# Other banks for the last row transposes, a new order on ScalarE, VectorE and GpSimd around the first feed-forward chunk, and three smaller moves further on

## The chip, the cores and the metric

One Trainium2 chip, all 8 cores, one launch. Every core runs the same program on its own share of the work and talks to no other. The metric is the device time of the slowest core in microseconds. The profile shows the slowest core of one execution, core 6.

## What is computed

One step of a two-layer decoder trunk (d = 1024, feed-forward width 2816), for 1024 prompt tokens, 16 meta tokens and 8 new tokens of each of 8 running sequences. Layer 0 mixes by pooling, layer 1 by latent attention; a dense gated feed-forward block follows each.

```python
hp = concat(meta_tokens, x_prompt)            # 1040 rows
# layer 0
mix = pool_mixer(x)                           # trailing means over 2, 4, 8, 16 rows, a linear map per group
x = LN(ALPHA * x + mix)
x = LN(ALPHA * x + (silu(x @ w_gate) * (x @ w_up)) @ w_down)
# layer 1
q_lat, q_pe, rows = mla_project(x)            # rms_norm(x @ w_dq) -> queries; x @ w_dkv -> latent rows and rotary keys
mix = mla_out(attention(q_lat, q_pe, rows))   # rows of one sequence come from a paged cache
x = LN(ALPHA * x + mix)
x = LN(ALPHA * x + swiglu(x))
```

Layer 0 is needed for all rows by every core, since all rows become keys, so each core computes it whole; of layer 1 a core computes its own 128 prompt rows and 8 new rows.

## The kernel before

The program is written engine by engine: five instruction lists (SP for loads, PE = TensorE, ACT = ScalarE, DVE = VectorE, POOL = GpSimd), each run strictly in the order written, held together by counting semaphores (`wait_ge`, `then_inc`). Nothing is planned at run time: where an instruction waits, all that stands behind it on its engine waits too.

**Rows and pieces.** The 1048 rows are eight tiles of 128 (`t` = 0 to 7) and one tail tile of 24 (`TAILSLOT`). For the feed-forward block of layer 0 they form two pieces: piece 0 is tiles 0 to 3, piece 1 tiles 4 to 7 and the tail. Matmul operands are split in a high part, rounded to the matmul's format, and a low part, the remainder, and each product takes three matmuls (lines 500 to 502). ACT makes high parts by a copy, DVE and POOL low parts by a subtraction.

**Up to the first feed-forward chunk.** A loop over the tiles does the pooling windows (PE, PSUM banks 0 to 3), the group maps (`mix`, banks 4 and 5), the addition to the row (DVE, counted in `mixed`), the row statistics (DVE), the scaling (ACT) and gain and bias (POOL, counted in `gained`; the tail's by DVE, `gained_dve`). Three tiles behind, `turn0(k)` transposes the finished tile `TURN_ORDER[k]` on PE, always into banks 6 and 7; `high0(k)` on ACT and `low0(k)` on DVE read it out (`high_t`, `low_t`), and `stash(k)` on ACT copies a raw part that is needed later (`stashed`). The next `turn0` waits for that `stash`. The last three, `turn0(6)` to `turn0(8)`, stand between the four product groups of piece 0 (`first_gate_up(0)`, in the order of banks 0, 3, 1, 2), and `turn0(8)` ahead of `first_gate_up(1)`. The order on DVE and ACT is laid out by hand to follow that.

**The feed-forward block of layer 0.** Its width is cut into 22 chunks of 128 (`NF`). Chunk 0 is computed plainly; from chunk 1 on the gate and up products use a scheme with fewer multiplications, for which sums of row parts must be there: `pair_sums(p)` on DVE (four additions in a chain), their high parts by ACT (`twin_high`, `t1_high`, `t3_high`) and low parts (`twins_low` on POOL, `t1_low`, `t3_low` on DVE). The weights get the like: `second_sums` and `second_sum_up` on DVE, copies on ACT, subtractions on POOL (`gu_high`, `gu_low`). For each piece, gate is passed through SiLU (ACT: `silu_own`, `silu_other`), multiplied with up (DVE: `first_columns` in chunk 0, `hidden` later), split (ACT `hidden_high`, POOL `half_low`), and `down(n, p)` on PE multiplies it with the down weights (`split_down` on ACT and `down_low` on POOL split these); `add_down` on DVE adds the result to the rows, and frees the PSUM bank for the second next `down`. PE's order is gate and up of piece 0, the previous chunk's `down` for the rows of piece 1, gate and up of piece 1, `down` for the rows of piece 0.

**The last chunk.** The key weights of layer 1 (`WKA`, `WKB`) are prepared there: `bias_row(c)` on DVE accumulates eight bias rows, then ACT multiplies the eight slices by a gain (line 1323), makes the high parts (`WKH`), and POOL the low parts. `bias_row(3)` to `(5)` stand ahead of the five `add_down(20, 4..8)`.

**Layer 1.** `latent_rows(i)`, `turn_keys(i)` and the query's latents alternate on PE; on DVE a loop over rounds `s` does for each tile the statistics, the low parts, the norms and the key parts (`keys_low`), and in round 12 the query norm (a reciprocal of `RQ`, four multiplications, counted in `q_norm`). After the attention, `column_norm(k)` normalises by columns, before (k = 0) and after (k = 1) the last feed-forward block: in three groups of columns (3, 3 and 2) DVE forms the residual `YT`, ACT squares it, DVE adds the squares of groups 0 and 1, and PE's `variance(k)` sums over the partitions, group 0 (the added squares) first, then group 2; ACT takes the root, DVE the reciprocal. `YG` is the residual times the gain, the operand of the first gate and up products.

Of the kernel before, what the change touches and what calls it, by code (L numbers as in the profile page):

```python
# [14 lines left out]
F32 = mybir.dt.float32  # L15
# [9 lines left out]
P = 128  # L25
# [54 lines left out]
TURN_ORDER = (0, 1, 2, 3, 4, 5, 6, TAILSLOT, 7)  # L80
LN1_ORDER = (0, TAILSLOT) + tuple(range(1, NPROMPT))
# [36 lines left out]
def hybrid_trunk(nc, a):  # L118
    ctx = ExitStack()
    with ctx:  # L120
# [376 lines left out]
        def _(pe):  # L497
# [71 lines left out]
            def turn0(k):  # L569
# [8 lines left out]
                if k >= 1:  # L578
                    pe.wait_ge(low_t, k)
                    pe.wait_ge(stashed, k)  # L580
                transposes(6, t, rows(t)).then_inc(turned, 1)
# [20 lines left out]
            def first_gate_up(p):  # L602

                for bank, w, half, low, step, count in ((0, (WA11, WA12), 0, 1, 3, 6), (3, (WS1, WA22), 0, 2, 1, 6),
                                                        (1, (WA11, WA12), 1, 1, 3, 8), (2, (WS1, WA22), 1, 2, 2, 8)):
                    if p == 0:
                        pe.wait_ge(low_t, 4)
                        pe.wait_ge(gu_low, 2 * low)
                    else:
                        pe.wait_ge(low_t, NT - 1 + half)  # L610
                        pe.wait_ge(combined, count)
# [493 lines left out]
        def _(act):  # L1105
# [25 lines left out]
            def high0(k):  # L1131
                t = TURN_ORDER[k]
                act.wait_ge(turned, k + 1)
                if t == TAILSLOT:
                    own, other, at = chunked(6, HALFTAIL), chunked(6, TAIL)[:, :, HALFTAIL:TAIL], slice(2 * P, WIDTH[1])
# [4 lines left out]
                copy(XH[t // 4][:, DC * half:DC * half + DC, piece_cols(t)], chunked(6, P)).then_inc(high_t, 1)  # L1140

            def stash(k):
# [3 lines left out]
                if t == TAILSLOT:  # L1146
                    own, other, at = chunked(6, HALFTAIL), chunked(6, TAIL)[:, :, HALFTAIL:TAIL], slice(2 * P, WIDTH[1])
# [4 lines left out]
                p, at, src = t // 4, piece_cols(t), chunked(6, P)  # L1152
# [116 lines left out]
            for t in range(NT + LAG0):  # L1269
                if 1 <= t <= NT and t - 1 not in VECTOR_NORMS:  # L1270
                    normalise(t - 1, t - 1)
                if t < NT:
# [3 lines left out]
                if LAG0 <= t < NT:  # L1276
# [6 lines left out]
            high0(NT - 3)  # L1283
            stash(NT - 3)
            silu_own(0, 0)
# [25 lines left out]
            for n in range(1, NF):  # L1311
# [5 lines left out]
                if n == NF - 1:  # L1317

                    act.wait_ge(wk_in, 32)
# [1097 lines left out]
```

## Time and profile before

| | |
|---|---|
| median of 3 runs (lowest, highest) | 1149.53 us (1149.01, 1150.05) |
| the profiled execution's own time | 1148.44 us |
| its span on core 6, the slowest | 1146.6 us (cores: 1141.5 to 1146.6) |
| around the span | 1.8 us |
| busy: PE, weight load, DVE, ACT, POOL | 1112.2 (97%), 1026.7 (90%), 659.2, 322.0, 371.8 us |
| mean granted TensorE clock, core 6 | 0.981 of full speed |

Times in a view count from the start of the span. A row of a timeline gives the start, the duration, the engine, the line of the kernel, the operation, what it writes and reads with the shapes, and in square brackets the time that the engine sat idle before it and whose work ended that. The duration of an instruction includes time that it stood still after it had started.

### The profile page before, as it was taken

Reading aid. Unit: us, or ns where it says so; the run is one execution under the profiler, and the core shown is the slowest. Engines: PE = TensorE matmul, PEld = TensorE weight load, DVE = VectorE, ACT = ScalarE, POOL = GpSimd, SP = SyncE. Lnnn points to the kernel's source line nnn. Section 1 sums busy time; section 2 is a strip of 40 time slices with the busy share of each in tenths; the row PEclk is TensorE's granted clock in tenths of the full one; section 3 lists DMA queues with packets and bytes.
Section 4 is the critical chain, followed back from the end, with each engine's and each line's share of the span. In section 5 each row is a group of like instructions: output and inputs, shape, how many; then the busy total and the mean of one; then the engine's idle time right before and its main releaser. Section 6 shows DMA issues by size and latency. Waiting matters only on the chain.

```text
span 1146.6 us, 19436 instructions; the slowest of 8 cores (1141.5 to 1146.6 us)
## 1 busy us (share of the span) xinstructions
PE 1112.2 (97%) x7825; PEld 1026.7 (90%) x7825; DVE 659.2 (57%) x1228; ACT 322.0 (28%) x675; POOL 371.8 (32%) x302
## 2 busy tenths in 40 slices
PE   8986999999999999999999999999999999999997
PEld 7976899999999999999999999998799978999997
DVE  2668565666555655665566556656765555274344
ACT  2554122222212222222122222223365533220001
POOL 0775334444334344433334444333723000000000
PEclk9998999999999999999999999999999999988999
DMA  9220111111111111111111111111710500599710
GB/s 259 57 68 1 56 56 49 44 38 38 56 56 56 56 43 51 31 45 56 57 55 56 41 52 28 48 56 63 234 62 11 182 3 1 173 332 347 285 76 21
DMA packets 21326, 94.49 MB, mean 82 GB/s; under 512 B 4012, under 2 KB 5204, under 8 KB 17780
## 3 DMA queue, kind: packets, MB, share of 16 engines
q1 hardware_dynamic: 20852, 91.93, 24.8%
q0 software_dynamic: 384, 1.31, 0.4%
q8 instruction: 62, 1.02, 0.4%
q14 instruction: 28, 0.23, 0.1%
HBM read 92.48 MB, written 0.87 MB: 81 GB/s over the span
## 4 chain that ended last, share of the span: by engine, by line
PE 89%; DVE 7%; ACT 2%; issue 1%; DMA 1%; SPq 0%; DVEq 0%; ACTq 0%
PE ps L500 23%; PE ps L502 22%; PE ps L501 22%; PE ps L1065 7%; PE ps L1076 3%; PE ps L565 1%; PE ps L987 1%; PE ps L678 1%; DMA PW<-pool_w 1%; DVE BNS L1556 1%; DVE XL L1604 1%; PE ps L923 1%; ACT XH L1109 1%; PE ps L507 1%; PE ps L802 1%
## 5 line engine op out<-in xcount | busy, mean ns | idle before, releaser
L500 PE MATMUL ps<-XH,WGH 128*128 128x256 f32 (+1 forms) x1282 | 365.9, 285 | 2.8 <-ACT C L1109 2.8
L501 PE MATMUL ps<-XL,WGH 128*128 128x256 f32 (+1 forms) x1282 | 364.7, 284 | 0.0
L502 PE MATMUL ps<-XH,WGL 128*128 128x256 f32 (+1 forms) x1282 | 364.6, 284 | 0.0
L500 PEld LDWEIGHTS ps<-XH,WGH 128*128 128x128 f32 x1282 | 243.7, 190 | 4.7 <-ACT C L1109 3.0
L501 PEld LDWEIGHTS ps<-XL,WGH 128*128 128x128 f32 x1282 | 244.0, 190 | 1.6
L502 PEld LDWEIGHTS ps<-XH,WGL 128*128 128x128 f32 x1282 | 243.9, 190 | 0.0
L1764 DVE SCALAR_TENSOR_TENSOR XR<-XR,ps 128x512 f32<-128x512 f32 x352 | 231.8, 685 | 1.7 <-PE ps L502 0.6
L500 PE MATMUL ps<-WDH,HH 128*128 128x512 f32 x352 | 142.2, 404 | 12.2 <-issue 5.8
L502 PE MATMUL ps<-WDH,HL 128*128 128x512 f32 x352 | 138.5, 393 | 0.0
L501 PE MATMUL ps<-WDL,HH 128*128 128x512 f32 x352 | 138.3, 393 | 0.0
L1716 DVE TENSOR_TENSOR U<-C,ps 128x256 f32<-128x256 f32 (+1 forms) x42 | 17.9, 427 | 167.4 <-PE ps L502 167.4
L2149 POOL TENSOR_TENSOR WGL<-WGF,WGH 128x768 fp32r<-128x768 f32 x40 | 73.5, 1861 | 84.7 <-ACT WGH L1109 84.7
L500 PEld LDWEIGHTS ps<-WDH,HH 128*128 128x128 f32 x352 | 66.9, 190 | 35.6 <-issue 14.6
L2186 POOL TENSOR_TENSOR WDL<-RAWD,WDH 128x1024 fp32r<-128x1024 f32 x22 | 53.4, 2429 | 136.6 <-ACT WDH L1109 136.6
L2192 POOL TENSOR_TENSOR HL<-U,HH 128x256 fp32r<-128x256 f32 x44 | 33.3, 758 | 197.0 <-ACT HH L1109 197.0
L1065 PE MATMUL ps<-XQ,RING 128*128 128x136 f32 x672 | 87.6, 292 | 0.0
L1065 PEld LDWEIGHTS ps<-XQ,RING 128*128 128x128 f32 x672 | 85.7, 203 | 0.0
L2149 POOL TENSOR_TENSOR WGL<-RAWG,WGH 128x640 fp32r<-128x640 f32 (+1 forms) x61 | 84.0, 1393 | 0.0
L502 PEld LDWEIGHTS ps<-WDH,HL 128*128 128x128 f32 x352 | 66.8, 190 | 14.7
L501 PEld LDWEIGHTS ps<-WDL,HH 128*128 128x128 f32 x352 | 67.0, 190 | 12.4
L1109 ACT ACTIVATE C<-ps 128x256 f32<-128x256 f32 (+1 forms) x42 | 16.3, 388 | 205.5 <-PE ps L502 205.5
L1109 ACT ACTIVATE WGH<-WGF 128x1152 fp32r<-128x1152 f32 (+1 forms) x42 | 35.2, 838 | 96.2 <-DVE WGF L1643 96.2
(298 smaller groups left out, 1604.7 us busy)
## 6 DMA issues: line engine op xcount, KB each, us to landing
RING<-w_ffn SPq DMA_DIRECT2D x22, 1536.0 KB, 14.2
RAWG<-w_gate_up SPq DMA_DIRECT2D x44, 512.0 KB, 5.8
RAWD<-w_down SPq DMA_DIRECT2D x22, 512.0 KB, 3.7
XR<-x_tiles SPq DMA_DIRECT2D x8, 512.0 KB, 13.0
WO<-w_o SPq DMA_DIRECT2D x8, 512.0 KB, 11.6
WDQ<-w_dq SPq DMA_DIRECT2D x1, 2048.0 KB, 10.4
WUQN<-w_uq_nope SPq DMA_DIRECT2D x1, 2048.0 KB, 18.6
PW<-pool_w SPq DMA_DIRECT2D x4, 256.0 KB, 11.1
```

What stands on the lines that cost most here:

```text
L500: pe.matmul(out, w[0], x[0], start=start, stop=False, skip_group_check=resumed)
L501: pe.matmul(out, w[0], x[1], start=False, stop=False, skip_group_check=resumed)
L502: return pe.matmul(out, w[1], x[0], start=False, stop=stop, skip_group_check=resumed)
L507: ins = pe.transpose(ps[:, b + c // 4, (c % 4) * P:(c % 4) * P + r], XR[0:r, t, c * P:(c + 1) * P], IDF[0:r, 0:r])
L1065: ins = pe.matmul(ps[:, 2 * m + n % 2, 0:NQ], w[:, DC * m + c, :], XQ2[:, c, :], start=(c == 0), stop=(c == DC - 1))
L1076: ins = pe.matmul(ps[:, 4 + b, at:at + NQ], w[:, 2 * DC + o, :], H1[:, n % 2, :], start=(n == 0 and at == 0), stop=False)
L1109: return act.activation(out, in_, ACT.Copy, scale=scale)
L1716: dve.tensor_tensor(U2[:, 0:w], C1[:, 0:w], ps[:, 2, 0:w], ALU.add).then_inc(combined, 1)
L1764: dve.scalar_tensor_tensor(XR[:, t, ds], XR[:, t, ds], ALPHA if n == 0 else 1.0, ps[:, b + half, :], ALU.mult, ALU.add).then_inc(added, 1)
L2149: pool.tensor_tensor(WGL[:, lo:hi, :], raw, WGH[:, lo:hi, :].bitcast(F32), ALU.subtract).then_inc(gu_low, 1)
L2186: pool.tensor_tensor(WDL[:], RAWD[:], WDH[:].bitcast(F32), ALU.subtract).then_inc(dn_low, 1)
L2192: pool.tensor_tensor(HL[:, part, :], raw[:, 0:2 * P].rearrange("p (k n) -> p k n", n=P), HH[:, part, :].bitcast(F32), ALU.subtract).then_i ...
```

## The change

`turn0(4)` goes to banks 0 and 1, `turn0(6)` and `turn0(8)` to banks 4 and 5; each transpose waits only for the last user of its own bank (`TURN_FREE`; `mixed` for `turn0(6)`), and the first product group, in bank 0, for the stash of tile 4. ACT and DVE take some of the tiles' `high0` and `low0` earlier in their lists. Behind the tile loop the lists of ACT, DVE and POOL are put in another order; the low parts of the first twins go from POOL to DVE. In the last chunk the `bias_row`s follow the `add_down`s, and the scaling of the key weights follows `split_down`, in two halves around `silu_own`; the copy of `MKEYS` follows `norm1(0)`. The query norm's reciprocal goes from round 12 to the middle of round 11. In `column_norm` the gain multiplication of each group follows its residual, the sum of squares follows the third residual, and `variance` takes group 2 first. The readers of the transposes (`high0`, `stash`, `low0`) take the bank from `TURN_BANK`, which is left out below.

```diff
TURN_ORDER = (0, 1, 2, 3, 4, 5, 6, TAILSLOT, 7)
+TURN_BANK = (6, 6, 6, 6, 0, 6, 4, 6, 4)
+TURN_FREE = (0, 1, 2, 3, 0, 4, 0, 6, 7)
 LN1_ORDER = (0, TAILSLOT) + tuple(range(1, NPROMPT))
...
                     pe.wait_ge(gained, 2 * norms(t))
-                if k >= 1:
-                    pe.wait_ge(low_t, k)
-                    pe.wait_ge(stashed, k)
-                transposes(6, t, rows(t)).then_inc(turned, 1)
+                if TURN_FREE[k]:
+                    pe.wait_ge(low_t, TURN_FREE[k])
+                    pe.wait_ge(stashed, TURN_FREE[k])
+                if k == 6:
+                    pe.wait_ge(mixed, NT)
+                transposes(TURN_BANK[k], t, rows(t)).then_inc(turned, 1)
...
                         pe.wait_ge(gu_low, 2 * low)
+                        if bank == 0:
+                            pe.wait_ge(stashed, 5)
                     else:
...
-                for g in (0, 2):
+                for g in (2, 0):
                     lo, n = GROUPS[g]
-                    pe.wait_ge(*((squared_sum, k + 1) if g == 0 else (squared, 3 * k + 3)))
+                    if g == 2:
+                        pe.wait_ge(squared, 3 * k + 3)
+                    else:
+                        pe.wait_ge(squared_sum, k + 1)
                     for c in range(lo, lo + n):
-                        ins = pe.matmul(ps[:, VAR_BANK[k], 0:NQ], ONES[:], SQR[:, c, :], start=(c == 0), stop=(c == DC - 1))
+                        ins = pe.matmul(ps[:, VAR_BANK[k], 0:NQ], ONES[:], SQR[:, c, :], start=(c == 6), stop=(c == 2))
                 ins.then_inc(ln_var, 1)
...
+                p, at, src = t // 4, piece_cols(t), chunked(TURN_BANK[k], P)
                 if t % 2 == 0:
...
                     normalise(t - 1, t - 1)
+                if NT - 2 <= t < NT:
+                    high0(t - LAG0)
                 if t < NT:
...
                     pool_copy(t + 2)
-                if LAG0 <= t < NT:
+                if LAG0 <= t < NT - 2:
                     high0(t - LAG0)
...
             high0(NT - 3)
+            silu_own(0, 0)
             stash(NT - 3)
-            silu_own(0, 0)
             high0(NT - 2)
...
             silu_other(0, 0)
+            high0(NT - 1)
+            split_down(0)
+            twin_high(0)
+            stash(NT - 1)
             hidden_high(0, 0, 1)
-            high0(NT - 1)
-            stash(NT - 1)
-            twin_high(0)
             t1_high(0)
-            silu_own(0, 1)
             act.wait_ge(summed, 4)
             copy(WGH[:, WS3:WSLOTS, :], WGF[:, WS3:WSLOTS, :]).then_inc(gu_high, 2)
+            silu_own(0, 1)
             t3_high(0)
-            split_down(0)
             hidden_high(0, 1, 0)
...
                 hidden_high(n, 0, 1)
-                if n == NF - 1:
-
-                    act.wait_ge(wk_in, 32)
-                    act.wait_ge(bk_tmp, DC)
-                    for c in range(DC):
-                        w = WKA[:, c, :] if c < 2 * KS else WKB[:, c - 2 * KS, :]
-                        act.activation(w, w, ACT.Copy, scale=G1T[:, c:c + 1]).then_inc(late_ready, 1)
                 copy_first(n, 1)
...
                 if n == NF - 1:
+                    act.wait_ge(wk_in, 32)
+                    act.wait_ge(bk_tmp, DC)
+                    for part in (range(4), range(4, DC)):
+                        for c in part:
+                            w = WKA[:, c, :] if c < 2 * KS else WKB[:, c - 2 * KS, :]
+                            act.activation(w, w, ACT.Copy, scale=G1T[:, c:c + 1]).then_inc(late_ready, 1)
+                        if part[0] == 0:
+                            silu_own(n, 1)
                     act.wait_ge(late_ready, DC)
...
                     copy(WKH[:, 0:2 * KS, :], WKA[:]).then_inc(wk_high, 1)
+                    silu_other(n, 1)
                     copy(WKH[:, 2 * KS:DC, :], WKB[:]).then_inc(wk_high, 1)
-                    silu_own(n, 1)
-                    silu_other(n, 1)
                     hidden_high(n, 1, 0)
...
                 hidden_high(n, 1, 1)
-            act.wait_ge(mask_in, 32)
-            act.wait_ge(hid_low, 4 * NF)
-            act.wait_ge(hid_tail, 2 * NF)
-            copy(MKEYS[ROPE:P], MSTAGE[ROPE:P]).then_inc(late_ready, 1)
...
             norm1(0)
+            act.wait_ge(mask_in, 32)
+            act.wait_ge(hid_low, 4 * NF)
+            act.wait_ge(hid_tail, 2 * NF)
+            copy(MKEYS[ROPE:P], MSTAGE[ROPE:P]).then_inc(late_ready, 1)
             std1(1)
...
                 dve.tensor_tensor(t4, t4, t2, ALU.subtract).then_inc(paired, 1)
+
+            def twins_low_dve(p):
+
+                dve.wait_ge(pair_high, 3 * p + 1)
+                dve.tensor_tensor(XL[p][:, XT2:XSLOTS, :], XF[p][:, XT2:XSLOTS, :], XH[p][:, XT2:XSLOTS, :].bitcast(F32),
+                                  ALU.subtract).then_inc(twin_low, 1)
...
                     statistics(t, t, r)
+                    if t == NT - 1:
+                        low0(t - LAG0)
                     if t in VECTOR_NORMS:
...
                     pool_halo(t + 2)
-                if LAG0 <= t < NT:
+                if LAG0 <= t < NT - 1:
                     low0(t - LAG0)
...
             first_columns(0, 0)
+            pair_sums(0)
+            low0(NT - 1)
             first_columns(0, 1)
-            low0(NT - 1)
-            pair_sums(0)
             second_sums()
+            twins_low_dve(0)
             t1_low(0)
-            t3_low(0)
             first_columns(1, 0)
             pair_sums(1)
+            t3_low(0)
             first_columns(1, 1)
...
                     hidden(n, 0)
+                    for p in range(4, NT):
+                        add_down(n - 1, p)
                     if n == NF - 1:
...
                             bias_row(c)
-                    for p in range(4, NT):
-                        add_down(n - 1, p)
                 if n >= 1:
...
-                    dve.wait_ge(q_cp, 5)
-                    dve.reciprocal(RQ[:], RQ[:]).then_inc(q_norm, 1)
                     dve.wait_ge(q_norm, 1)
...
                         step(s - lag)
+                    if s == 11 and lag == 5:
+                        dve.wait_ge(q_cp, 5)
+                        dve.reciprocal(RQ[:], RQ[:]).then_inc(q_norm, 1)
                 if s == NT:
...
                 dve.wait_ge(skip_centred, k + 1)
+                if k == 0:
+                    dve.tensor_copy(YG[:, :, NQ:NQ + 1], B2T[:].unsqueeze(2)).then_inc(rescaled, 1)
                 for g, (lo, n) in enumerate(GROUPS):
...
                                              ).then_inc(residual, 1)
-                    if g == 1:
+                    if g == 2:
                         dve.wait_ge(squared, 3 * k + 2)
                         dve.tensor_tensor(SQR[:, 0:3], SQR[:, 0:3], SQR[:, 3:6], ALU.add).then_inc(squared_sum, 1)
-                if k == 0:
-                    dve.tensor_copy(YG[:, :, NQ:NQ + 1], B2T[:].unsqueeze(2)).then_inc(rescaled, 1)
-                for g, (lo, n) in enumerate(GROUPS):
                     dve.wait_ge(residual, 3 * k + g + 1)
-                    dve.tensor_tensor(YG[:, lo:lo + n, 0:NQ], YT[:, lo:lo + n], gain[:, lo:lo + n].unsqueeze(2).broadcast_to(
-                        [P, n, NQ]), ALU.mult).then_inc(rescaled, 1)
+                    dve.tensor_tensor(YG[:, part, 0:NQ], YT[:, part], gain[:, part].unsqueeze(2).broadcast_to([P, n, NQ]),
+                                      ALU.mult).then_inc(rescaled, 1)
                 dve.wait_ge(ln_sd, k + 1)
...
-            hidden_low(0, 0)
-            twins_low(0)
+            half_low(0, 0, 0)
+            down_low(0)
+            half_low(0, 0, 1)
             pool.wait_ge(gu_high, 6)
...
                                ).then_inc(gu_low, 2)
-            down_low(0)
             pool.wait_ge(gu_high, 7)
```

## Rows read from the trace of the kernel before

**Rows 1.** Timeline of PE, 62 to 122 us, the instructions behind a wait.

```profile
63.90 1.07 PE L507 MATMUL ps<-IDF,XR 128*128 128x128 f32 x8 [0.83 <-ACT XF L1109]
69.37 1.06 PE L507 MATMUL ps<-IDF,XR 128*128 128x128 f32 x8 [0.84 <-ACT XF L1109]
...
75.29 1.06 PE L507 MATMUL ps<-IDF,XR 128*128 128x128 f32 x8 [1.99 <-ACT XF L1109]
79.74 0.64 PE L507 MATMUL ps<-IDF,XR 24*128 24x24 f32 x8 [0.52 <-ACT XF L1109]
...
104.91 0.76 PE L500 MATMUL ps<-WDH,HH 128*128 128x512 f32 x1 [5.82 <-issue]
...
112.68 0.79 PE L500 MATMUL ps<-WDH,HH 128*128 128x512 f32 x1 [2.98 <-DVE XR L1764]
121.61 0.38 PE L500 MATMUL ps<-XH,WGH 128*128 128x256 f32 x1 [2.79 <-ACT C L1109]
```

**Rows 2.** PE's waits over the span: line, releaser, us in total, times, longest.

```profile
PE ps L500 <- DVE T L1754: 1.6, 1, 1.6
PE ps L1044 <- DVE SQR L2074: 1.4, 2, 0.9
PE ps L742 <- DVE KTL L1877: 1.3, 1, 1.3
```

**Rows 3.** Timeline of POOL, 71 to 104 us.

```profile
72.00 2.52 POOL L2160 TENSOR_TENSOR WGL<-RAWG,WGH 128x640 fp32r<-128x640 f32 x1
...
77.96 2.37 POOL L2144 TENSOR_TENSOR XR<-XR,GB 128x1024 f32<-128x1024 f32 x1
...
94.97 3.51 POOL L2166 TENSOR_TENSOR XL<-XF,XH 128x1536 fp32r<-128x1536 f32 x1 [6.86 <-ACT XH L1109]
...
101.74 3.06 POOL L2186 TENSOR_TENSOR WDL<-RAWD,WDH 128x1024 fp32r<-128x1024 f32 x1
```

**Rows 4.** Timeline of DVE, 88 to 112 us.

```profile
88.30 1.23 DVE L1604 TENSOR_TENSOR XL<-ps,XH 128x1024 fp32r<-128x1024 f32 x1 [1.46 <-ACT XH L1109]
89.45 0.95 DVE L1612 TENSOR_TENSOR XF<-XF,XE 128x768 f32<-128x768 f32 x1
...
95.66 3.64 DVE L1623 TENSOR_TENSOR XL<-XE,XH 128x768 fp32r<-128x768 f32 x1 [0.56 <-ACT XH L1109]
...
102.86 2.79 DVE L1612 TENSOR_TENSOR XF<-XF,XE 128x804 f32<-128x804 f32 x1
...
111.48 0.55 DVE L1699 TENSOR_TENSOR WGF<-RAWG 128x384 f32<-128x384 f32 x1
```

**Rows 5.** Stretches: us, busy (count) of PE, PEld, DVE, ACT, POOL; granted clock, DMA.

```profile
88.30:111.50 23.20, 15.59 (x100) 14.09 (x98) 21.38 (x17) 7.96 (x12) 14.36 (x5) 0.85 0.00 1
104.90:109.50 4.60, 4.59 (x12) 3.49 (x12) 4.53 (x3) 0.00 (x0) 4.43 (x2) 0.58 0.01 4
```

**Rows 6.** DMA issues of the page: KB each, median us to landing.

```profile
RAWD<-w_down SPq DMA_DIRECT2D x22, 512.0 KB, 3.7
XR<-x_tiles SPq DMA_DIRECT2D x8, 512.0 KB, 13.0
```

**Rows 7.** Timeline of DVE, 789 to 793 us.

```profile
789.72 2.37 DVE L1775 SCALAR_TENSOR_TENSOR BKV<-WKA,B1T,BKV 128x320 f32<-128x320 f32 x3
```

**Rows 8.** Timeline of all engines, 875 to 877 us.

```profile
875.81 0.49 ACT L1109 ACTIVATE KTH<-ps 128x384 fp32r<-128x384 f32 x1 [1.50 <-PE ps L742]
...
876.34 0.56 DVE L1877 TENSOR_TENSOR KTL<-ps,KTH 128x384 fp32r<-128x384 f32 x1
```

**Rows 9.** Timeline of all engines, 1002 to 1005 us.

```profile
1002.82 0.58 DVE L2074 TENSOR_TENSOR SQR<-SQR 128x408 f32<-128x408 f32 x1 [0.61 <-ACT SQR L1526]
...
1003.32 0.43 DVE L2070 SCALAR_TENSOR_TENSOR YT<-XQ,ps 128x272 f32<-128x272 f32 x1
...
1003.46 1.54 PE L1044 MATMUL ps<-SQR,ONES 128*128 128x136 f32 x10 [0.48 <-DVE SQR L2074]
...
1003.79 0.43 ACT L1526 ACTIVATE SQR<-YT 128x272 f32<-128x272 f32 x1 [1.00 <-DVE YT L2070]
```

More of the change, by code:

```diff
@@ L1134, in high0 @@
                 if t == TAILSLOT:
-                    own, other, at = chunked(6, HALFTAIL), chunked(6, TAIL)[:, :, HALFTAIL:TAIL], slice(2 * P, WIDTH[1])
+                    own, other, at = chunked(TURN_BANK[k], HALFTAIL), chunked(TURN_BANK[k], TAIL)[:, :, HALFTAIL:TAIL], slice(2 * P, WIDTH[1])
                     copy(XH1[:, 0:DC, at], own)
@@ L1139, in high0 @@
                 half = t % 2
-                copy(XH[t // 4][:, DC * half:DC * half + DC, piece_cols(t)], chunked(6, P)).then_inc(high_t, 1)
+                copy(XH[t // 4][:, DC * half:DC * half + DC, piece_cols(t)], chunked(TURN_BANK[k], P)).then_inc(high_t, 1)
             def stash(k):
@@ L1146, in stash @@
                 if t == TAILSLOT:
-                    own, other, at = chunked(6, HALFTAIL), chunked(6, TAIL)[:, :, HALFTAIL:TAIL], slice(2 * P, WIDTH[1])
+                    own, other, at = chunked(TURN_BANK[k], HALFTAIL), chunked(TURN_BANK[k], TAIL)[:, :, HALFTAIL:TAIL], slice(2 * P, WIDTH[1])
                     copy(XF[1][:, XT2:XSLOTS, at], own[:, 0:2 * KS])
@@ L1151, in stash @@
                     return
-                p, at, src = t // 4, piece_cols(t), chunked(6, P)
+                p, at, src = t // 4, piece_cols(t), chunked(TURN_BANK[k], P)
                 if t % 2 == 0:
@@ L1316, in _ @@
                 hidden_high(n, 0, 1)
+                copy_first(n, 1)
+                split_down(n)
                 if n == NF - 1:
@@ L1320, in _ @@
                     act.wait_ge(bk_tmp, DC)
-                    for c in range(DC):
-                        w = WKA[:, c, :] if c < 2 * KS else WKB[:, c - 2 * KS, :]
-                        act.activation(w, w, ACT.Copy, scale=G1T[:, c:c + 1]).then_inc(late_ready, 1)
-                copy_first(n, 1)
-                split_down(n)
-                if n == NF - 1:
+                    for part in (range(4), range(4, DC)):
[4 more added lines that the diff above has]
+                            silu_own(n, 1)
                     act.wait_ge(late_ready, DC)
@@ L1597, in low0 @@
                 if t == TAILSLOT:
-                    own, other, at = chunked(6, HALFTAIL), chunked(6, TAIL)[:, :, HALFTAIL:TAIL], slice(2 * P, WIDTH[1])
+                    own, other, at = chunked(TURN_BANK[k], HALFTAIL), chunked(TURN_BANK[k], TAIL)[:, :, HALFTAIL:TAIL], slice(2 * P, WIDTH[1])
                     dve.tensor_tensor(XL1[:, 0:DC, at], own, XH1[:, 0:DC, at].bitcast(F32), ALU.subtract)
@@ L1603, in low0 @@
                 x, at, slots = t // 4, piece_cols(t), slice(DC * (t % 2), DC * (t % 2) + DC)
-                dve.tensor_tensor(XL[x][:, slots, at], chunked(6, P), XH[x][:, slots, at].bitcast(F32), ALU.subtract
+                dve.tensor_tensor(XL[x][:, slots, at], chunked(TURN_BANK[k], P), XH[x][:, slots, at].bitcast(F32), ALU.subtract
                                   ).then_inc(low_t, 1)
```

## The prediction

> **What bounds the kernel now.** First the page's busy shares: PE is busy for 1112.2 of 1146.6 us, so a change of order can only win where PE stands still. Then PE's waits and its timeline. In the first 122 us PE stands seven times behind other engines, 0.83, 0.84, 1.99, 0.52, 5.82, 2.98 and 2.79 us [rows 1], 15.8 us in sum. Later there is one stand of 1.6 us for the tail's addition T, 1.3 us for KTL, and 1.4 us in two parts (0.5 and 0.9) for the added squares [rows 2]. Between them PE runs through the 22 chunks without a gap, so what PE is early at 121.61 it is still early at the end. Third, what the first stands wait for: the lists of DVE and POOL [rows 3, 4] and a view of their busy time [rows 5].
>
> The reader is to see this in them: a DVE subtraction of 768 elements started at 95.66 and took 3.64 us, where an addition of the same size at 89.45 took 0.95 [rows 4]. POOL's subtraction that had begun at 94.97 ended at 98.48 [rows 3]; the DVE instruction ended 0.82 us later. At 102.86 again: 2.79 us, ended 0.85 us behind POOL's, which ran from 101.74 to 104.80. So a DVE instruction with two operands in SBUF stands until POOL's is over. DVE instructions that read one operand from PSUM, as low0 at 88.30 with 1.23 us [rows 4], show no such stand. From 88.3 to 111.5 DVE is busy for 21.38 us [rows 5]; its clean work there is 1.23 (low0) + 3.8 (four additions at 0.95) + 1.65 (three weight sums at 0.55) + 1.9 (t1_low, t3_low) + 0.85 (two products, estimated at half of low0's length) + 3.9 (four additions of 804 elements) = 13.3 us. The other 9.9 us of the 23.2 are standstill or waits, against five POOL instructions of about 11.6 us (14.36 shown less what they stood for DVE in turn). That is 0.85 us of loss for each us of POOL.
>
> **The change, part by part.**
>
> *The turns.* turn0(4) and turn0(5) stood for the stash of the tile before them; with a bank of its own the first has no such wait, and the second waits for an earlier stash. The tile's map behind turn0(4) may then wait a little for the row addition that frees its banks; of these 1.67 us I count none, since POOL sets the time next: turn0(6) at 75.29 loses its 1.99 us, but the product group behind it needs POOL's subtraction of 72.00, which ends at 74.52 [rows 3] and is not moved: PE stands there instead. The group starts at about 74.6 where it started some 0.9 us behind 75.29, so 1.6 us are kept. The tail's 0.52 goes as well, since its stash is then long past: 2.1, taken as 2.2 with the dispatch of the group. So turn0(8), and low0(8) behind it, come at 86.1 in place of 88.30. What hides the earlier high0 and low0 is idle time of ACT and DVE; the added wait of bank 0 for stash 4 is over before turn0(5) is.
>
> *From low0(8) to second_sum_up.* This sets the end of the start-up: second_sum_up (111.48) is the last DVE instruction before add_down, which lets PE go on at 112.68, and its sum opens POOL's remaining list, behind which t1_low(1), t3_high(1) and copy_first(1, 0) release PE at 121.61. Those lists are not changed, so the 10.1 us from 111.48 to 121.61 stay, and the gain is what second_sum_up gains. New on DVE: pair_sums(0) (3.8 us) stands ahead of low0(8), where DVE idles for PE; twins_low_dve (1536 elements, estimated 1.8 us, under twice 0.95) is added. Clean work from the end of low0(8) at 87.35: 0.42 + 1.65 + 1.8 + 0.95 + 0.42 + 3.9 + 0.95 + 0.42 = 10.5 us. POOL's work beside it is down_low 2.4, two halves of the hidden parts 0.7 each, two weight subtractions 2.6 and 2.4 (all by size from 2.37 for 1024 [rows 3]): 8.8 us, as the twins' 3.51 are gone. At 0.85 each, DVE loses 7.4 us. second_sum_up: 87.35 + 10.5 + 7.4 = 105.3, **6.2 us earlier**. Bounds: no loss at all gives 97.9 (13.6 earlier, when all seven stands are gone), all of POOL's 8.8 plus another 3.5 for the twins gives 110.2 (1.3 earlier). I take the value by the measured ratio.
>
> The Trainium skill has a rule here, GPSIMD Engine Reference, section Specifications: GpSimd's SBUF interfaces are shared with VectorE, and it contends with VectorE instructions that have two SBUF inputs. The rows at 95.66 and 102.86 agree with it. It speaks against one part: the twins' subtraction has two SBUF inputs, so on DVE it is itself held. By the rule the part is worth 6.2 us, without it the 13.6 of the lower bound.
>
> PE needs the down weights for its first down. split_down(0) now stands early on ACT, down_low ahead of a half on POOL, so the 5.82 us stand goes; PE's piece 1 then ends at 104.91 - 5.82 - 2.2 = 96.9, two downs follow (12 matmuls, 4.59 us at clock 0.58 [rows 5], so 2.7 at full clock), and the third stands for add_down from about 99.6 to 106.5 (112.68 is 1.2 behind second_sum_up). In the stand's place before, the granted clock was 0.58 for 4.6 us afterwards [rows 5], between the levels 1.2 and 2.4 GHz; I expect the same behind the new stand, at no cost, since copy_first releases PE later.
>
> *The last chunk.* Three bias rows, 2.37 us from 789.72 [rows 7], stood ahead of T; PE's 1.6 us [rows 2] are shorter than that. Moved behind five additions, they are done in DVE's idle time, and the key weights' scaling and high parts follow on ACT among waits for PE. SiLU slips by under 1 us, with several us to its reader. **1.6 us**; if the cover failed (key weights' low parts late for latent_rows(0), which comes behind all of the last chunk's nine downs) nothing would be left: bound 0. MKEYS behind norm1(0) takes ACT time where only a later round reads it: 0.
>
> *The reciprocal.* PE's 1.3 us stand for KTL, which starts at 876.34; KTH, which it reads, ends on ACT at 875.81 + 0.49 = 876.30 [rows 8]. DVE was not late there, so moving the reciprocal frees nothing that PE waits for: **0**. In round 11 it delays keys_low(5) and a latent addition by some 0.6 us, behind which PE has a product of 8 blocks in hand; bounds 0 and +0.6.
>
> *The column norms.* For k = 0 the output map ended at 1003.46 - 0.48 = 1002.98; the sum of squares had started at 1002.82, ahead of the third residual at 1003.32 [rows 9]. Now the residual must come first: 1002.98 + 0.43, then ACT's square 0.43 and, beside it, the sum 0.58, so variance starts at about 1004.0, 0.55 us later. Group 2 first does not help, as the two come together. All that follows (root, reciprocal, first products) hangs on variance, and the YG products that are earlier were not awaited. For k = 1 a gain product (about 0.5) and the residual go ahead of the sum, which had waited for ACT: 0.15 later. **0.7 us lost**; bounds -0.1 and +1.0.
>
> **Sum.** -6.2 - 1.6 + 0 + 0.7 = -7.1 us. The profiled execution took 1148.44 us, 1.09 below the median of the runs, so it would be 1141.3; on the median 1149.53 it is **1142.4 us**. With all bounds: -15.3 to +0.3.
>
> **Rivals.**
> 1. *DVE loses less.* The instructions may fall between POOL's: POOL then is idle for long, waiting for ACT. At half of POOL's 8.8 us second_sum_up is at 102.3, 9.2 earlier: -10.1, 1139.4 us. For it: POOL's list has new waits for ACT. Against: in the rows nearly every DVE instruction of that kind was caught.
> 2. *The chain through ACT costs as before.* t3_high, hidden_high and the weight copies now wait in one row behind t1_low; if DVE loses 9.9 us as before, second_sum_up is at 107.8: -3.7 in that part, -4.6 in all, 1144.9 us.
> 3. *The stand only moves*: 110.2 and a last chunk that wins little: about -1.5, 1148 us, no change that shows. Against it: the twins leave POOL, and pair_sums(0) leaves the chain.
> 4. *Slower: split_down(0) holds ACT for the down weights.* It now stands ahead of twin_high, the stash and all behind. The load is issued when POOL's gain and bias end, 77.96 + 2.37 = 80.33 [rows 3], and lands 3.7 us later by the median [rows 6]; ACT comes to it at about 86, 2 us later. Each us beyond costs one. The kernel turns slower once it lands after 93, 13 us after its issue, which the x_tiles loads needed in the crowd at the start [rows 6]. At 17 us it would be 97: +11 - 7.1, 1153 us. Only 1 MB of other loads is near it, so it is unlikely.
>
> **How the numbers follow.** Forecast (1140.6 to 1144.1) 0.55, rival 1 0.20, rival 2 0.15, rival 3 0.06, rival 4 0.04. The range 1138.5 to 1145.8 takes in the forecast, rival 2 and most of rival 1. A change of 0.2% (2.3 us) is about what a measurement of this kernel can tell from none: faster 0.90 (forecast, rivals 1 and 2), same 0.06, slower 0.04.
>
> **What the profile of the changed kernel would show.** PE: no stand in front of the first down, one of 6 to 7 us in front of the third; the stand for copy_first of about 2.8 us, ending near 115.4 in place of 121.61. DVE: second_sum_up near 105.3; low0(8) near 86.1; no T wait of 1.6 us at the last chunk; the KTL stand of 1.3 us still there; variance of k = 0 behind a stand of about 1.0 us. I am wrong if PE's first-chunk stands come to under 5 or over 12 us in sum, if T's stand comes back elsewhere in the last chunk, or if the KTL stand goes.

## The result and the profile after

Four runs of the changed kernel took 1141.8 us in the median (1139.85 to 1146.10), beside 1149.31 for four of the kernel before: a ratio of 0.9937, 95% interval 0.9914 to 0.9961. The forecast was 1142.4. The profiled execution is the slowest of the four, 1146.1 us; why, stands further down.

Its slowest core, 3, can be laid beside core 6 of before without any shift: the fifth row addition of 1024 elements starts at 44.71 us here and at 44.72 there. PE's stands of the start-up, and its granted clock in three stretches (columns as in [rows 5]):

```profile
64.46 3.61 PE L567 MATMUL ps<-PW,PLT 128*24 128x256 f32 x16 [0.53 <-DVE XR L1676]
74.68 0.35 PE L502 MATMUL ps<-XH,WGH 128*128 128x256 f32 x1 [1.85 <-POOL WGL L2180]
...
106.03 0.80 PE L502 MATMUL ps<-WDH,HH 128*128 128x512 f32 x1 [6.17 <-DVE XR L1783]
114.92 0.39 PE L502 MATMUL ps<-XH,WGH 128*128 128x256 f32 x1 [1.42 <-ACT C L1118]
```

```profile
86.30:104.80 18.50, 13.56 (x100) 12.70 (x98) 18.25 (x14) 8.02 (x13) 10.54 (x5) 1.00 0.00 1
74.68:79.28 4.60, 4.60 (x40) 4.43 (x41) 2.66 (x6) 2.11 (x5) 4.52 (x2) 1.00 0.67 228
106.03:110.63 4.60, 4.60 (x11) 3.67 (x12) 3.42 (x6) 2.73 (x3) 4.60 (x4) 0.50 0.00 0
```

Seven stands of 15.8 us [rows 1] have become four of 10.0. The turns' own stands are gone; new are 0.53 us for a row addition and 1.85 for POOL's weights. The stand for the down weights is gone, the one in front of the third down has grown from 2.98 to 6.17 us, and copy_first releases PE at 114.92 in place of 121.61. (Two stands of 1.1 and 2.7 to 2.8 us lie ahead of 62 us in both kernels, and the change touches neither.) DVE and POOL in that time, where [rows 3, 4] were read before:

```profile
86.31 1.23 DVE L1615 TENSOR_TENSOR XL<-ps,XH 128x1024 fp32r<-128x1024 f32 x1 [1.74 <-ACT XH L1118]
87.45 0.41 DVE L1727 TENSOR_TENSOR C<-U,ps 128x256 f32<-128x256 f32 x1
87.77 2.35 DVE L1709 TENSOR_TENSOR WGF<-RAWG 128x384 f32<-128x384 f32 x1
...
91.72 1.75 DVE L1634 TENSOR_TENSOR XL<-XF,XH 128x1536 fp32r<-128x1536 f32 x1
93.39 3.42 DVE L1640 TENSOR_TENSOR XL<-XE,XH 128x768 fp32r<-128x768 f32 x1
...
100.16 3.02 DVE L1629 TENSOR_TENSOR XF<-XF 128x804 f32<-128x804 f32 x1
...
104.84 0.55 DVE L1718 TENSOR_TENSOR WGF<-RAWG 128x384 f32<-128x384 f32 x1
```

```profile
87.29 2.42 POOL L2206 TENSOR_TENSOR WDL<-RAWD,WDH 128x1024 fp32r<-128x1024 f32 x1 [5.53 <-ACT WDH L1118]
...
93.21 2.79 POOL L2232 TENSOR_TENSOR WGL<-WGF,WGH 128x1152 fp32r<-128x1152 f32 x1 [2.48 <-ACT WGH L1118]
99.41 2.91 POOL L2235 TENSOR_TENSOR WGL<-RAWG,WGH 128x1024 fp32r<-128x1024 f32 x1 [3.41 <-ACT WGH L1118]
```

The long DVE instructions are held by POOL's, as before: t1_low ends at 96.81, 0.81 us behind POOL's end at 96.00. The product at 87.45, which reads PSUM, takes 0.41 us inside POOL's instruction of 87.29. The twins, now on DVE, run where POOL is idle and take 1.75 us. second_sum_up is at 104.84, 6.64 earlier.

Further on, PE's waits (line, releaser, us in total, times, longest), and the variance of k = 0 on all engines, as in [rows 9]:

```profile
PE ps L502 <- DVE XR L1783: 11.6, 3, 6.2
PE ps L567 <- DVE PLT L1601: 2.8, 1, 2.8
PE ps L1053 <- ACT SQR L1537: 2.2, 2, 1.2
...
PE ps L748 <- DVE KTL L1897: 1.3, 1, 1.3
```

```profile
998.21 0.44 DVE L2093 SCALAR_TENSOR_TENSOR YT<-XQ,ps 128x272 f32<-128x272 f32 x1 [0.47 <-PE ps L993]
998.57 0.57 DVE L2097 TENSOR_TENSOR SQR<-SQR 128x408 f32<-128x408 f32 x1
998.68 0.43 ACT L1537 ACTIVATE SQR<-YT 128x272 f32<-128x272 f32 x1 [0.99 <-DVE YT L2093]
...
999.16 1.69 PE L1053 MATMUL ps<-SQR,ONES 128*128 128x136 f32 x10 [0.99 <-ACT SQR L1537]
```

T's 1.6 us [rows 2] are gone, KTL's 1.3 are as before, and the variance waits 2.2 us in place of 1.4. Of the 11.6 us in the first of these waits, 5.26 are of this execution: on cores 2 and 3 alone DVE stood, for 4.46 and 4.79 us, in front of one row addition (on core 3 at 816.31), with no releaser on its core, and these two spans are 1143.0 and 1144.3 us where the other six are 1135.0 to 1138.4.

```profile
811.31 0.21 DVE L1569 BATCH_NORM_AGGREGATE MV<-BNS 128x2 f32<-128x12 f32 x1
816.31 1.28 DVE L1783 SCALAR_TENSOR_TENSOR XR<-XR,ps 128x512 f32<-128x512 f32 x2 [4.79 <-remote]
```

In three of the four sets of runs that follow, some cores fell to a mean granted clock of 0.97 and less in many executions, of the kernel before too, so the ratios below leave out the slowest executions, and the spans of single cores with at least 0.988 ("clear cores") are compared, by their medians, with those of the kernel before from the same set.

### The profile page after: what moved, and what is told of

Same layout as the page of the kernel before. It is cut to its first block, busy times and chain, and to the rows that moved or that the text cites. A ratio compares the mean times of both kernels' runs of the same rounds, so it can differ in the third digit from the quotient of the medians.

```text
span 1144.3 us, 19434 instructions; the slowest of 8 cores (1135.0 to 1144.3 us)
## 1 busy us (share of the span) xinstructions
PE 1113.1 (97%) x7825; PEld 1028.6 (90%) x7825; DVE 659.1 (58%) x1229; ACT 322.2 (28%) x675; POOL 367.9 (32%) x301
## 4 chain that ended last, share of the span: by engine, by line
PE 90%; DVE 4%; POOL 1%; issue 1%; ACT 1%; DMA 1%; another core or an unknown queue 0%; SPq 0%; DVEq 0%; POOLq 0%; ACTq 0%
PE ps L502 23%; PE ps L504 22%; PE ps L503 22%; PE ps L1074 7%; PE ps L1085 4%; PE ps L993 1%; PE ps L567 1%; PE ps L684 1%; DMA PW<-pool_w 1%; PE ps L929 1%; PE ps L509 1%; DVE BNS L1567 1%; PE ps L808 1%; PE ps L755 1%; PE ps L552 1%
## 5 line engine op out<-in xcount | busy, mean ns | idle before, releaser
L502 PE MATMUL ps<-WDH,HH 128*128 128x512 f32 x352 | 142.7, 405 | 11.6 <-DVE XR L1783 11.6
```

What stands on the lines that cost most here:

```text
L502: pe.matmul(out, w[0], x[0], start=start, stop=False, skip_group_check=resumed)
```

## The experiments

| kernel | ratio to before (95%) | clear cores, us (number) | before, clear cores |
|---|---|---|---|
| start-up alone | 0.9944 (0.9910, 0.9978) | 1128.1 (28) | 1134.9 (64) |
| last chunk alone | 0.9993 (0.9973, 1.0013) | 1132.5 (30) | 1134.9 (64) |
| changed, old norms | - | 1125.7 (12) | 1134.9 (64) |
| changed, old reciprocal | 1.0047 (0.9962, 1.0131) | 1126.4 (32) | 1134.9 (64) |
| banks of the turns alone | 1.0010 (0.9926, 1.0094) | 1133.3 (29) | 1135.2 (98) |
| changed, again | 1.0004 (0.9933, 1.0076) | 1126.0 (48) | 1135.2 (98) |
| POOL's work in pieces | 0.9938 (0.9921, 0.9956) | - | - |
| POOL's work deferred | 0.9910 (0.9893, 0.9928) | - | - |
| twins back on POOL | 0.9959 (0.9946, 0.9973) | - | - |
| reordered | 0.9886 (0.9865, 0.9907) | - | - |
| reordered further | 1.0014 (0.9937, 1.0091) | 1121.8 (30) | 1135.2 (98) |
| reordered, one wait cut | 0.9899 (0.9836, 0.9961) | 1118.8 (66) | 1134.5 (98) |

Spans of clear cores scatter by a standard deviation of 1.0 to 2.2 us, so a difference of their medians is uncertain by half a us and more. Between landmarks PE's times repeat to about 0.02 us where the granted clock is 1.00, and these stretches tell parts of under 1 us: from the output map's last stand (0.49 us, behind ACT) to the variance of k = 0, from there to that of k = 1, and, where nothing else holds DVE, from the tail's sum (PE's matmul that adds up T) to KTL's stand. The changed kernel was not run in the set of the four kernels from "POOL's work in pieces" to "reordered"; what is won there over the changed kernel is read from the traces, or from the two ratios to before.

**Start-up alone.** Kept of the diff: banks, turns and the lists around the first chunk.

```diff
+TURN_BANK = (6, 6, 6, 6, 0, 6, 4, 6, 4)
...
+            pair_sums(0)
+            low0(NT - 1)
             first_columns(0, 1)
-            low0(NT - 1)
-            pair_sums(0)
```

> The kernel before with the start-up part alone (banks of the turns, orders of ACT, DVE and POOL around the first chunk). Theory: this part carries almost all: on one core PE leaves the copy_first stand 6 to 7 us earlier, so 1142.6 to 1143.3 us against 1149.4; T's stand of 1.6 us in the last chunk, the KTL stand of 1.26 and the variance stands of 0.48 and 0.94 stay as before. Rival: the earlier PE is worth less than its stands, because later chunks give part of it back; then the time is above 1145 though the start-up shows the 6 to 7 us.

Clear cores: 1134.9 - 1128.1 = 6.8 us. The stands for T (1.6), KTL (1.3) and the variance (1.4) are as before. The theory holds, and no loss further on shows.

**Last chunk alone.**

```diff
+                    for p in range(4, NT):
+                        add_down(n - 1, p)
                     if n == NF - 1:
                         for c in (3, 4, 5):
                             bias_row(c)
-                    for p in range(4, NT):
-                        add_down(n - 1, p)
```

> The kernel before with the last chunk's part alone. Theory: T's stand of 1.6 us goes, the tail sum and all behind it come 1.6 us earlier on the same core, 1147.8 us against 1149.4. Rival: the waits behind it (key weights, KTL) take it back: T's stand is gone but KTL's stand grows by as much, and the time stays within 0.05% of before.

T's stand is gone, KTL's is 1.26 us. Clear cores are 2.4 us faster by their medians and 2.1 by their means, which their scatter (1.6 us on 30 cores) can't tell from the stand's 1.6; the ratio can't tell it from none. The rival falls, as KTL's stand has not grown.

**The changed kernel with the old norms, and with the old reciprocal.**

```diff
-                    if g == 2:
+                    if g == 1:
                         dve.wait_ge(squared, 3 * k + 2)
```

> The changed kernel with the column norms and the variance order as before. Theory: the new order costs 0.7 us, so this one is 0.6 to 0.8 us faster than the changed kernel (about 1141 us), the variance stands are 0.48 and 0.94 us again in place of 0.99 and 1.17, and the root and the first products behind them come that much earlier. Rival: the earlier YG products pay it back behind the variance, then the spans from the KTL stand to the end agree with the changed kernel's within 0.2 us.

```diff
-                    if s == 11 and lag == 5:
-                        dve.wait_ge(q_cp, 5)
-                        dve.reciprocal(RQ[:], RQ[:]).then_inc(q_norm, 1)
```

> The changed kernel with the query norm's reciprocal in round 12 as before. Theory: no difference (within 0.3 us), the KTL stand is 1.26 us in both, since KTL follows ACT's KTH there and not the reciprocal. Rival: the reciprocal in round 11 delays keys_low and a latent addition; then this one is up to 0.6 us faster behind the KTL stand.

The wait for the added squares with the old norms, in place of the 2.2 us above:

```profile
PE ps L1050 <- DVE SQR L2092: 1.4, 2, 0.9
```

On cores at granted clock 1.00 the output map's stand to the variance of k = 0 takes 6.30 us with the old norms and 6.82 with the new, and from there to k = 1 126.25 and 126.36: the new order costs 0.52 + 0.11 = 0.63 us, and clear cores say 0.7 (1126.4 - 1125.7), which alone would prove nothing. Behind k = 1 some 0.1 us is paid back (8.2 us to the end of the span in place of 8.3), so about 0.5 stays and the rival falls. The reciprocal changes nothing: from the tail's sum to KTL's stand 64.15 us in either round, the stand 1.26.

**The turns alone.** Banks, waits, and high0 and low0 early in the loop; the lists behind it as before.

> The kernel before with the banks of the turns alone (with high0 and low0 early in the loop; the lists behind the loop as before). Theory: turn0(4) to the tail lose their stands but one of 1.8 us for POOL's weights comes in place, low0(8) is 2.2 us earlier, and all behind it, held by DVE as before, follows by as much: 2.0 to 2.2 us, 1147.5 us against 1149.7; the order of the lists is then worth the other 4 to 4.5 us of the start-up. Rival: the turns are worth the whole start-up gain (6 us), since POOL's twins, not moved, also come earlier; or nothing, if the 5.8 us stand for the down weights grows by what the turns give.

Clear cores win 1.9 us by their medians and only 0.9 by their means; the trace is firmer. The stand of 1.84 us for POOL's weights has come in place of the turns', and where the clock holds behind it (core 6) low0(8) starts 41.6 us behind the fifth row addition in place of 43.6, 2.0 earlier. The 5.8 us for the down weights stay, and second_sum_up starts 23.17 us behind low0(8) as before (109.29 and 86.12 on core 6). The lists alone are then worth 6.8 - 1.9 = 4.9 us by the medians; between these two landmarks they win 23.17 - 18.53 = 4.64.

**POOL's work in pieces, deferred, and increased.** The suspected cost is POOL's work beside DVE's. From low0(8) to second_sum_up the changed kernel takes 104.84 - 86.31 = 18.53 us, on every core.

```diff
+            for lo in range(WS3, WSLOTS, KS):
+                ins = pool.tensor_tensor(WGL[:, lo:lo + KS, :], WGF[:, lo:lo + KS, :], ...
```

> The changed kernel with two of POOL's weight subtractions of the start-up in three pieces each (1152 elements in 384, 1024 in 384, 384 and 256). In the changed kernel second_sum_up starts 18.5 us behind low0(8) (102.50 against 83.97 on core 4), and these two instructions hold a DVE instruction each (3.42 and 3.02 us where 0.95 and 1.00 are clean). Theory: DVE and POOL take turns, and DVE loses about 0.85 us for each us that POOL works, however it is cut: second_sum_up stays within 1 us of 18.5, the time within 1 us of the changed kernel's. Rival: DVE only waits for the end of the instruction that is under way; then each stand is at most one piece (1 us), second_sum_up comes about 3 us earlier (15.5 behind low0(8)), and copy_first's release too.

```diff
             half_low(0, 0, 1)
+            pool.wait_ge(summed, 5)
             pool.wait_ge(gu_high, 6)
```

> The changed kernel with POOL's weight subtractions of 1152 and 1024 elements made to wait for second_sum_up, so that they run beside additions that read PSUM. Theory: the stands of DVE go with them: t1_low(0) takes 0.95 us in place of 3.42, the fourth pair sum 1.0 in place of 3.02, t3_low(0) 1.0 in place of 1.47, second_sum_up starts 13.6 us behind low0(8) in place of 18.5, PE's stand in front of the third down falls from 6.17 to about 1.3 us, and the release by copy_first comes 3 to 4 us earlier (held by ACT's list behind t1_low(1)); the time falls by about 3 us. Rival: POOL's list becomes the bound, the subtractions for chunk 1 end as late as before (22 us behind low0(8)) and PE stands for them; then nothing is won.

```diff
             half_low(0, 0, 1)
+            twins_low(0)
             pool.wait_ge(gu_high, 6)
...
-            twins_low_dve(0)
```

> The changed kernel with the low parts of the first twins on POOL again, behind its two halves of the hidden parts. Theory, by 0.85 us of loss for each us of POOL: DVE saves its own 1.75 us and loses 3.0 to POOL's 3.5, second_sum_up comes 1.2 us later (19.7 behind low0(8)) and copy_first's release too. Rival, from the rule that an instruction of DVE with two operands in SBUF is itself held: the move of the twins to DVE cost what it takes there, so second_sum_up comes 1.7 us earlier (16.8 behind low0(8)).

DVE on core 2, t1_low and the second pair sums, first with POOL's work in pieces, then deferred; last, with the twins on POOL, the third weight sum and the pair sums:

```profile
92.06 1.77 DVE L1640 TENSOR_TENSOR XL<-XE,XH 128x768 fp32r<-128x768 f32 x1
...
95.61 1.70 DVE L1625 TENSOR_TENSOR XE<-XE,XF 128x804 f32<-128x804 f32 x1
97.34 1.69 DVE L1627 TENSOR_TENSOR XF<-XF 128x804 f32<-128x804 f32 x1
```

```profile
89.71 0.95 DVE L1640 TENSOR_TENSOR XL<-XE,XH 128x768 fp32r<-128x768 f32 x1
...
91.95 0.99 DVE L1625 TENSOR_TENSOR XE<-XE,XF 128x804 f32<-128x804 f32 x1
92.98 0.99 DVE L1627 TENSOR_TENSOR XF<-XF 128x804 f32<-128x804 f32 x1
```

```profile
88.68 3.67 DVE L1713 TENSOR_TENSOR WGF<-RAWG,WGF 128x384 f32<-128x384 f32 x1
...
94.43 2.86 DVE L1623 TENSOR_TENSOR XF<-XF,XE 128x804 f32<-128x804 f32 x1
97.33 3.02 DVE L1625 TENSOR_TENSOR XE<-XE,XF 128x804 f32<-128x804 f32 x1
```

In pieces, five DVE instructions are held for 0.5 to 0.8 us each in place of two for 2 to 2.5, and the stretch is 17.41 us: the engines take turns, and cutting POOL's work wins 1.1 us there, and nothing in the time (0.9938 beside the changed kernel's 0.9937). Deferred, DVE's instructions are clean and the stretch is 13.48: what POOL did there (2.68 + 2.37 + 0.73 = 5.8 us clean) had cost 5.05, or 0.87 us for each us. The row additions that POOL's work now lies under read PSUM and take 0.61 us each, 0.62 in the kernel before. Of the 5.05 us 1.9 reach the tail's sum (758.5 us behind the fifth row addition, 760.4 in the changed kernel, on cores whose low0(8) is 43.1 behind it in both), since PE now stands 1.58 and 3.31 us for POOL's weights, which the rival foresaw. With the twins on POOL the stretch is 20.18, 1.65 longer (the theory had 1.2), and the ratio 0.9959 beside 0.9937. The move to DVE was worth 1.65 us of the stretch, and its rival falls. The Trainium skill, SBUF — State Buffer, section "SBUF: two separate sides", says that what the two share is locked by whichever starts first, for its whole instruction, and not divided; the rows agree, 0.81 us behind POOL's end in one and one piece each in the other.

**Reordered, and reordered further.** With the old norms, POOL behind the pair sums, two of DVE's additions earlier, copy_first ahead of t3_high:

```diff
-            t3_low(0)
             first_columns(1, 1)
...
+            pool.wait_ge(paired, 8)
...
                 copy_first(n, 0)
+                if n == 1:
+                    t3_high(1)
```

> The changed kernel with the column norms as before, POOL's two weight subtractions behind the second pair sums, t3_low(0) behind the second addition of a down, and on ACT copy_first(1, 0) ahead of t3_high(1). Theory: the loss of DVE (4.5 us) goes, and the additions and copy_first no longer stand at the end of their lists; PE's stand in front of the third down falls from 6.17 to under 2 us, the release by copy_first is 4 to 6 us earlier, 0.63 us come from the norms: 5 to 6 us faster than the changed kernel. Rival: PE then waits in front of chunk 1 for POOL's weight subtractions, and at most 2 us are won.

> The kernel of the run before it (reordered start-up, column norms as before) with three more moves: second_sum_up ahead of first_columns(1, 1), POOL's two weight subtractions behind second_sum_up in place of the pair sums, and both halves of the hidden parts of piece 1 on POOL behind the last weight subtraction. There second_sum_up was held to 2.96 us by POOL, PE stood 2.69 us in front of the third down, then 1.50 for POOL's weights. Theory: second_sum_up takes 0.55 us again, the stand in front of the third down falls below 0.6 us, the stand for POOL's weights grows to 2.5 to 3 us, as POOL ends only 0.7 us earlier: 0.7 to 1.2 us faster, about 1135 us. Rival: POOL alone sets the end; then the stand for its weights is longer by all that PE is early, and nothing is won.

The first took 1135.91 us in the median. Its tail's sum is 4.4 us earlier than the changed kernel's, and 0.5 to 0.6 come from the norms: its theory holds in sum, and its rival's 2 us fall. PE's stands on core 2:

```profile
101.57 0.50 PE L502 MATMUL ps<-WDH,HH 128*128 128x512 f32 x1 [2.69 <-DVE XR L1781]
107.14 0.39 PE L502 MATMUL ps<-XH,WGH 128*128 128x256 f32 x1 [1.50 <-POOL WGL L2169]
113.48 0.38 PE L502 MATMUL ps<-XH,WGH 128*128 128x256 f32 x1 [1.41 <-DVE U L1733]
```

The stand in front of the third down is 2.69 us and not under 2, as POOL, let go a moment too early, held second_sum_up for 2.96. The second kernel mends just that (the stand is 0.28) and wins nothing: PE stands 1.9 and 1.9 us for POOL's weights instead, and the tail's sum comes 755.8 to 757.2 us behind the fifth row addition (the texts on record call it the fourth) on its cores 0 to 3, in the first 755.3 to 756.5 on cores 1 to 7, with low0(8) at 43.1 in all. Its rival was right.

**One wait cut in two.** The reordered kernel with

```diff
+                        pe.wait_ge(gu_low, 3 if bank == 3 else 2 * low)
...
+                        if p == 0 and bank == 3 and c == KS:
+                            pe.wait_ge(gu_low, 4)
```

> The reordered kernel (POOL's subtractions behind the pair sums, column norms as before) with one wait of PE cut in two: the second product group of the first chunk starts when the low parts of its first three blocks are there, and waits for those of the other five (640 elements, held on POOL until 72.3 us) only in front of the fourth. Behind that stand of 1.84 us some cores had a granted clock of 0.66 for 5 us and low0(8) 1.5 us later (43.1 us behind the fourth row addition of 1024 elements in place of 41.6). Theory: nine matmuls (1.1 us) run in the stand, 0.7 us of it are left, low0(8) comes 40.5 us behind that addition on cores whose clock stays, and behind so short a stand it stays on all: 1.1 us faster at full clock, 2.6 where the clock had fallen, 1134 to 1135 us. Rival: the clock falls there on some cores as before, whatever the length of the stand; then low0(8) is at 42.0 on these, and the time wins at most 1.1 us.

```profile
72.69 0.38 PE L502 MATMUL ps<-XH,WGH 128*128 128x256 f32 x1 [0.70 <-POOL WGL L2182]
```

The stand is 0.70 us on all eight cores, low0(8) comes 40.5 us behind the fifth row addition on all, and the granted clock in the 5 us behind the stand is 1.00 on all: the theory holds and the rival falls. The tail's sum comes 752.7 to 753.3 us behind that addition, in the reordered kernel 754.5 on core 0, where the clock held, and 755.3 to 756.5 on the others. Clear cores are 15.7 us faster than before (1118.8 and 1134.5), the most of any version that has such cores; the time of whole runs doesn't tell it from the reordered kernel's (0.9899 and 0.9886).

**The changed kernel again.**

> The changed kernel itself once more, on the chip of the two runs before it. Theory: 7 to 7.5 us faster than before, stands as in its first trace (6.17 in front of the third down with the granted clock near 0.5 behind it, 1.3 to 2.8 for copy_first); the stand of 5 us at 811 us on cores 2 and 3 was of that execution alone and doesn't come again. Rival: it comes again on the same cores, as part of the change.

On cores 4 to 7 the stands are the same (6.17 in front of the third down; the granted clock in the 4.6 us behind it 0.50 on two cores and 0.69 on two, and copy_first's stand 1.35 and 1.55 us on the former, 2.77 on the latter). Clear cores win 9.2 us by their medians and 8.4 by their means, more than expected; the ratio (1.0004) can't tell the kernel from before. The standstill at 811 us didn't come again. Smaller ones of DVE, of 1.6 to 2.5 us in front of the same row addition or its second half, are on cores 2 and 3 of the run with the old reciprocal and on core 7 of the one with a wait cut, and the kernel with the turns alone, whose last chunk is as before, lost 2.8 us on core 7 between the tail's sum and KTL's stand. So it isn't a fixed part of the change. What it waits for stays open: the trace names nothing on the core, while the page gathers and the query weights were landing.

## Why the prediction came out

- **Turns** (-2.2): low0(8) came at 86.31, forecast 86.1; alone they bring it 2.0 us forward. The stand for POOL's weights at 74.6 came at 74.68. What the step missed is the clock behind it: on half of the cores low0(8) is 1.5 us later for it (below).
- **Lists** (-4.0 of the 6.2): measured 4.64 between low0(8) and second_sum_up, 4.9 by the medians. The deferred kernel leaves the stands of 1.8 and 0.4 us at the weight sums, so the clean stretch is 13.48 - 2.2 = 11.3 us and DVE lost 7.2, beside 7.4 forecast. The forecast had 1.25 + 10.5 us of clean work from the start of low0(8), 0.45 too much; with the 0.2 of the loss that is why the term came out 0.6 too small. second_sum_up came at 104.84 (105.3), the stand in front of the third down at 106.03 with 6.17 us (106.5, 6 to 7). The 10.1 us from there to copy_first's release stayed 10.08. Rival 1 (102.3) and rival 2 (107.8) lie to either side; rivals 3 and 4 did not occur: split_down(0) ran at 86.17 with no wait for its load.
- **The price of 0.85** on which the lists' term stands came out (0.87 when POOL's work was deferred), but its working doesn't carry it. The 9.9 us that it divides hold DVE's waits for ACT (0.56 us [rows 4] and the 0.91 below); without them it is 8.4 / 11.6 = 0.72, by which the loss would have been forecast as 6.4 us, where 7.2 came. That it fitted is partly luck. Nor does low0 at 88.30 show that a read of PSUM is not held, as POOL was idle then (from 88.12 to 94.97); the product at 102.52, inside POOL's instruction of 101.74, does:

```profile
100.21 2.38 DVE L1629 TENSOR_TENSOR XL<-XF,XH 128x768 fp32r<-128x768 f32 x1 [0.91 <-ACT XH L1109]
102.52 0.42 DVE L1708 TENSOR_TENSOR U<-C,ps 128x268 f32<-128x268 f32 x1
```

- **The stand for copy_first**, forecast 2.8, is 1.42 on this core: behind the long stand PE ran at granted clock 0.50, the lower level of 1.2 GHz, for 4.6 us, and came later itself. The step mis-sized the stand, not the release. The 2.8 us were those of core 6 of before, whose clock was 0.68 there; on the five cores of before with 0.50 the same stand was 1.23 to 1.46 us.
- **Last chunk** (-1.6): the stand went, and clear cores won 2.4 by their medians, 2.1 by their means. That more than the stand was won is not shown.
- **Reciprocal** (0): 0. **Norms** (+0.7): 0.63 up to k = 1, about 0.5 to the end.
- **Sum**: -6.8 - 2.4 + 0 + 0.7 = -8.5 on clear cores, and the changed kernel measured -8.5 and -9.2 there (with old reciprocal, and as it is). By means it is -8.1, beside -8.3 and -8.4. The forecast of -7.1 is some 1.2 to 2 short there, and near the -7.5 of its own four runs (-4.5 to -9.9 by their interval), whose granted clocks were 0.978 to 0.985. Each term has the right sign; the lists were sized 0.6 us too small, and the rest of the difference is not shown to belong to any one term.
- **The rule on contention** of the Trainium skill (GPSIMD Engine Reference, section Specifications) made the twins on DVE look doubtful. They were not held (1.75 us, estimated 1.8), as POOL has nothing to do at that moment; on POOL they cost 1.65 us more.

## What to carry to other kernels

An instruction's price on DVE depends on what POOL does at that moment: lay POOL's work under DVE's reads of PSUM, not under its sums of two SBUF operands, and expect little from cutting it into pieces. A freed stand shows its successor in the same trace, so ask for it before moving work; cutting the wait itself (starting on the blocks that are there) brought low0(8) 1.1 us forward where the clock had held and 2.6 where it had fallen. Parts of under 1 us are read between landmarks on cores of equal granted clock, not from medians of whole runs.

## What the runs showed of the hardware

The same stand of 1.84 us, for the same weights, left the granted clock at 1.00 on core 4 and brought 0.66 over the next 5 us on core 5 of one execution of the changed kernel (the stretch ahead of it and the one behind, for each core):

```profile
67.40:72.40 5.00, 3.16 (x28) 2.95 (x26) 4.92 (x7) 3.43 (x6) 5.00 (x4) 1.00 0.00 0
72.40:77.40 5.00, 5.00 (x44) 4.83 (x44) 3.06 (x7) 2.48 (x9) 4.92 (x2) 1.00 0.60 175
```

```profile
66.90:71.90 5.00, 3.16 (x28) 2.96 (x27) 4.93 (x7) 3.42 (x6) 5.00 (x4) 1.00 0.00 0
71.90:76.90 5.00, 5.00 (x32) 4.82 (x32) 2.19 (x3) 1.69 (x3) 4.92 (x2) 0.66 0.69 210
```

44 matmuls on the one, 32 on the other: it costs low0(8) 1.5 us (43.1 us behind the fifth row addition in place of 41.6). Of before, three cores in eight show the like (44.6 in place of 43.6). Behind 0.70 us it was 1.00 on all eight cores of one execution. Behind the 2.69 us in front of the third down of the reordered kernel it was 1.00 on five cores and 0.66, 0.72 and 0.50 on three (cores 0, 3 and 7).

The other thing is a longer loss that no stand explains. The same 836 matmuls between KTL's stand and the output map's take 118.5 us on one core and 135.0 on another, busy all the time, at granted clock 1.00 and 0.82; first core 0 with the old reciprocal, then core 4 with the old norms, on one chip:

```profile
880.00:998.00 118.00, 117.43 (x835) 104.32 (x833) 60.11 (x110) 40.70 (x90) 1.99 (x6) 1.00 0.21 70
```

```profile
866.00:1000.00 134.00, 134.00 (x836) 119.78 (x834) 60.13 (x110) 40.88 (x89) 2.01 (x6) 0.82 0.20 64
```

In other executions such a loss lies in the chunks (700.7 us in place of 688.7) or between the two variances (136.65 in place of 126.25; 134.6 to 136.9 on every core of the two profiled executions of the result). 0.82 lies between the two levels of 1.2 and 2.4 GHz. It is larger than anything that this change brought.
